# Attention: turned probabilities leave PSUM in nine pieces of four blocks per head, with another order of row tiles

**Profile.** How to read it: one execution, slowest core, us unless ns; L and a number is a source line. 1 busy time by engine, 2 the same in 40 slices (tenths; PEclk the granted TensorE clock), 3 DMA queues, 4 the chain that set the end, 5 groups by cost and what they waited for, 6 DMA issues and landing times.

```text
span 960.9 us, 17257 instructions
## 1 busy us (share of the span) xinstructions
PE 947.5 (99%) x6406; PEld 671.3 (70%) x6406; DVE 812.9 (85%) x1410; ACT 575.2 (60%) x1076; POOL 353.1 (37%) x393
## 2 busy tenths in 40 slices
PE   9999999999999999999999999998999999999998
PEld 8788544444688887644457999996788888887443
DVE  5798899899865579988887899998999999998763
ACT  6443544424434454454646888866899989997230
POOL 0002233222000002235412577875652478894220
PEclk9999999999999999999999999999999999999999
DMA  9320422111054422332123264566676775460231
GB/s 305 45 61 23 110 77 56 44 45 45 1 175 155 152 67 67 107 112 58 31 72 111 89 205 150 204 181 176 119 163 145 171 150 122 82 179 2 88 110 65
DMA packets 165347, 103.74 MB, mean 108 GB/s; under 512 B 75272, under 2 KB 149520, under 8 KB 165008
## 3 DMA queue, kind: packets, MB, share of 16 engines
q1 hardware_dynamic: 159216, 102.25, 38.0%
q10 hardware_dynamic: 6048, 0.39, 0.5%
HBM read 56.48 MB, written 29.36 MB: 89 GB/s over the span
## 4 chain that ended last, share of the span: by engine, by line
PE 72%; DVE 19%; POOL 3%; issue 3%; ACT 2%; DVEq 0%; POOLq 0%; ACTq 0%
PE banks L111 19%; PE banks L113 19%; PE banks L112 19%; PE banks L2728 7%; PE banks L2746 2%; PE banks L2748 2%; PE banks L2747 2%; DVE heads_y L2480 1%; POOL heads_prod L2616 1%; DVE heads_x L2476 1%; DVE heads_x L2475 1%; DVE front_lt L1223 1%; DVE heads_ss L2522 1%; PE banks L2756 1%; DVE front_l L1223 1%
## 5 line engine op out<-in xcount | busy, mean ns | idle before, releaser
L2497 DVE TENSOR_TENSOR heads_pt_lo<-banks,heads_pt_hi 128x512 f16<-128x512 f32 (+2 forms) x192 | 102.1, 554 | 10.8 <-ACT heads_pt_hi L2360 7.8
L2360 ACT ACTIVATE heads_pt_hi<-banks 128x512 f16<-128x512 f32 (+2 forms) x192 | 89.1, 487 | 9.1 <-PE banks L2728 8.9
L2748 PE MATMUL banks<-heads_v,heads_pt_lo 128*128 128x64 f16 x576 | 71.1, 194 | 0.0
L2747 PE MATMUL banks<-heads_v,heads_pt_hi 128*128 128x64 f16 x576 | 71.0, 194 | 0.0
L2489 DVE CUSTOM_DVE_ANT_0 heads_probs_big<-banks,heads_mask,score_scale 128x1024 f32<-128x1024 f32 (+1 forms) x64 | 68.6, 1072 | 2.9 <-PE banks L113 2.7
L2746 PE MATMUL banks<-heads_v,heads_pt_hi 128*128 128x64 f16 x576 | 70.9, 194 | 0.0
L2728 PE MATMUL banks<-ident,heads_probs_big 128*128 128x128 f32 x416 | 69.5, 281 | 1.2 <-ACT heads_probs_big L2351 1.1
L2351 ACT ACTIVATE heads_probs_big<-heads_probs_big,heads_neg_max 128x1024 f32<-128x1024 f32 (+1 forms) x64 | 63.4, 990 | 8.8 <-DVE heads_neg_max L2489 7.7
L111 PE MATMUL banks<-heads_k_t,heads_q_t 96*128 96x512 f16 (+2 forms) x192 | 63.0, 328 | 1.0 <-DVE heads_neg_max L2489 1.0
L111 PE MATMUL banks<-front_act_hi,front_w_hi 128*128 128x512 f32 x160 | 63.8, 399 | 0.0
L113 PE MATMUL banks<-front_act_hi,front_w_lo 128*128 128x512 f32 x160 | 62.4, 390 | 0.0
(11 more groups left out here) (489 smaller groups left out, 3114.5 us busy)
## 6 DMA issues: line engine op xcount, KB each, us to landing
qk_scratch<-heads_y SPq DMA_DIRECT2D x22, 512.0 KB, 3.7
front_x<-in_x_t SPq DMA_DIRECT2D x16, 512.0 KB, 5.3
front_raw<-in_w_in_ab SPq DMA_DIRECT2D x14, 512.0 KB, 5.1
qk_scratch<-heads_last_y SPq DMA_DIRECT2D x10, 512.0 KB, 3.8
front_w<-in_w_out_ab SPq DMA_DIRECT2D x8, 512.0 KB, 3.9
x_scratch<-front_x SPq DMA_DIRECT2D x8, 512.0 KB, 3.9
v_scratch<-heads_v SPq DMA_DIRECT2D x32, 128.0 KB, 3.0
heads_v_st<-v_scratch SPq DMA_DIRECT2D x8, 512.0 KB, 5.2
```

The costliest lines, as they stand in the source:

```text
L2360: nc.scalar.activation(pt_hi[:, q % PIECES, :width], t_ps[:, banks[("piece", n, k)] % 3, :width], ACT.Copy).then_inc(pt_high, 1)
L2497: nc.vector.tensor_tensor(pt_lo[:, q % PIECES, :width], t_ps[:, banks[("piece", n, k)] % 3, :width], pt_hi[:, q % PIECES, :width], ALU.sub ...
L2747: nc.tensor.matmul(o_part, pt_hi[:, q % PIECES, blk], v2[e][:, j, VH:], start=False, stop=False)
L2748: last = nc.tensor.matmul(o_part, pt_lo[:, q % PIECES, blk], v2[e][:, j, :VH], start=False, stop=(j == i))
```

**Starting point.**

- median of three runs: 961.5 us (960.9 to 961.76)
- profiled execution: span 960.9 us
- TensorE, VectorE, ScalarE, GpSimd busy in the span: 947.5, 812.9, 575.2, 353.1 us
- the first turning of probabilities (L2728) starts at: 661.5 us
- the last one starts at: 880.1 us
- `low` (L2497), 192 instructions: 102.1 us; 688 ns for 512 columns (96), 553 for 384 (32), 419 for 256 (32), from 279 for 128 (32)
- `high` (L2360), 192 instructions: 89.1 us; 593 ns for 512 columns, 498 for 384, 375 for 256
- turning (L2728), 576 blocks: 128x128 float32 each

**Task.**

```python
def block(i):                                   # Q_BLOCK = 128 queries
    start = i * Q_BLOCK
    qb = lax.dynamic_slice_in_dim(q, start, Q_BLOCK, axis=1)
    s = jnp.einsum('bqhd,bkhd->bhqk', qb, k, preferred_element_type=jnp.float32) * scale
    q_idx = start + jnp.arange(Q_BLOCK)
    s = jnp.where(k_idx[None, :] <= q_idx[:, None], s, -jnp.inf)
    p = jax.nn.softmax(s, axis=-1)
    return jnp.einsum('bhqk,bkhd->bqhd', p.astype(v.dtype), v)
```

**Change tried.** Pieces are listed by hand for one head: nine pieces of four blocks, in which a tile's last blocks may share a piece with the next tile's. A pair in the list is (place in the order, block). The order of the tiles becomes 7, 3, 5, 1, 6, 0, 4, 2, and the places of the outputs follow it. A shared piece is turned in the step of its later tile. All pieces are 512 columns wide, before 512, 384, 256 or 128.

```diff
--- before.py
+++ after.py
@@ -46,7 +46,11 @@
 SCALE = float(QKH) ** -0.5
 MASKED = -1e30
 PAIRS = HEADS // 2
-ORDER = (7, 3, 6, 2, 5, 1, 4, 0)
+ORDER = (7, 3, 5, 1, 6, 0, 4, 2)
+PIECE_BLOCKS = ([(0, j) for j in range(4)], [(0, j) for j in range(4, 8)], [(1, j) for j in range(4)],
+                [(2, j) for j in range(4)], [(2, 4), (2, 5), (3, 0), (3, 1)],
+                [(4, j) for j in range(4)], [(4, 4), (4, 5), (4, 6), (5, 0)],
+                [(6, j) for j in range(4)], [(6, 4), (7, 0), (7, 1), (7, 2)])
 BLK = 2 * P
 UP = 2.0 ** 12
 TINY = 1e-30
@@ -2174,16 +2178,22 @@
     def tile_of(n):
         return divmod(n, NT)[0], ORDER[n % NT]
 
-    def pieces(i):
-
-        return [range(b, min(b + 4, i + 1)) for b in range(0, i + 1, 4)]
-
-    PER_HEAD = sum(len(pieces(i)) for i in range(NT))
-
-    def piece_no(n, k):
+    PER_HEAD = len(PIECE_BLOCKS)
+
+    def pieces_at(n):
 
         h, p = divmod(n, NT)
-        return PER_HEAD * h + sum(len(pieces(ORDER[x])) for x in range(p)) + k
+        return [PER_HEAD * h + x for x, blocks in enumerate(PIECE_BLOCKS) if blocks[-1][0] == p]
+
+    def blocks_of(q):
+
+        h, x = divmod(q, PER_HEAD)
+        return [(NT * h + p, j) for p, j in PIECE_BLOCKS[x]]
+
+    def last_piece(n):
+
+        h, p = divmod(n, NT)
+        return PER_HEAD * h + max(x for x, blocks in enumerate(PIECE_BLOCKS) if any(at == p for at, _ in blocks))
 
     def turn_step(pair, c):
 
@@ -2192,9 +2202,9 @@
     banks, n_banks = {}, 0
     for n in range(N + BEHIND + TURN_LAG + 1):
         if n < N:
-            for k in range(len(pieces(tile_of(n)[1]))):
-                banks[n_banks] = (pt_low, piece_no(n, k) + 1)
-                banks[("piece", n, k)] = n_banks
+            for q in pieces_at(n):
+                banks[n_banks] = (pt_low, q + 1)
+                banks[("piece", q)] = n_banks
                 n_banks += 1
         for pair in range(PAIRS):
             for c in range(2):
@@ -2223,16 +2233,14 @@
 
     def group_tiles(tile, g):
 
-        half = 1 if g % 2 == 0 else 0
-        return tile.rearrange("p (a c b) -> p a c b", a=2, c=2)[:, :, half, :]
+        return tile.rearrange("p (a b) -> p a b", b=2)[:, :, 1 - g % 2]
 
     def pair_tiles(pair, g, e):
-        half = 1 if g % 2 == 0 else 0
-        return o_pair[:, pair % 2, :, e * VH:(e + 1) * VH].rearrange("p (a c b) d -> p a c b d", a=2, c=2)[:, :, half]
+        return o_pair[:, pair % 2, :, e * VH:(e + 1) * VH].rearrange("p (a b) d -> p a b d", b=2)[:, :, 1 - g % 2]
 
     def o_slot(i):
 
-        return i // 4 * 2 + i % 2
+        return i // 2
 
     def sync(sp):
         def load_group(g):
@@ -2351,17 +2359,14 @@
             nc.scalar.activation(row, row, ACT.Exp, bias=neg_max[:, h % 2, i:i + 1], scale=-1.0,
                                  accum_out=total[:, h % 2, i:i + 1]).then_inc(exp_done, 1)
 
-        def high(n, k):
-            width = len(pieces(tile_of(n)[1])[k]) * P
-            q = piece_no(n, k)
+        def high(q):
             act.wait_ge(pt_ready, q + 1)
             if q >= PIECES:
                 act.wait_ge(pv_done, q - PIECES + 1)
-            nc.scalar.activation(pt_hi[:, q % PIECES, :width], t_ps[:, banks[("piece", n, k)] % 3, :width],
-                                 ACT.Copy).then_inc(pt_high, 1)
+            nc.scalar.activation(pt_hi[:, q % PIECES], t_ps[:, banks[("piece", q)] % 3], ACT.Copy).then_inc(pt_high, 1)
 
         def copy_out(g):
-            act.wait_ge(pv_done, piece_no(4 * g + 3, len(pieces(ORDER[(4 * g + 3) % NT])) - 1) + 1)
+            act.wait_ge(pv_done, last_piece(4 * g + 3) + 1)
             if g >= 2:
                 act.wait_ge(o_scaled, g - 1)
             nc.scalar.activation(o_raw[:, g % 2], o_ps[:, g % 2, :, :VH], ACT.Copy,
@@ -2412,8 +2417,8 @@
         act.wait_ge(out.normed, 1)
         for n in range(N + BEHIND):
             if n < N:
-                for k in range(len(pieces(tile_of(n)[1]))):
-                    high(n, k)
+                for q in pieces_at(n):
+                    high(q)
             if n + AHEAD < N:
                 exponentials(n + AHEAD)
             if n >= BEHIND and (n - BEHIND) % 4 == 3:
@@ -2485,17 +2490,15 @@
             width = (i + 1) * P
             dve.wait_ge(s_ready, n + 1)
             if n >= 4:
-                dve.wait_ge(pt_ready, piece_no(n - 4, len(pieces(tile_of(n - 4)[1])) - 1) + 1)
+                dve.wait_ge(pt_ready, last_piece(n - 4) + 1)
             nc.vector.tensor_tensor_reduce(probs(n, 0, width), scores(i, 0, width), mask[:, S - width:],
                                            score_scale[:], 3e38, ALU.add, ALU.min,
                                            neg_max[:, h % 2, i:i + 1]).then_inc(s_free, 1)
 
-        def low(n, k):
-            width = len(pieces(tile_of(n)[1])[k]) * P
-            q = piece_no(n, k)
+        def low(q):
             dve.wait_ge(pt_high, q + 1)
-            nc.vector.tensor_tensor(pt_lo[:, q % PIECES, :width], t_ps[:, banks[("piece", n, k)] % 3, :width],
-                                    pt_hi[:, q % PIECES, :width], ALU.subtract).then_inc(pt_low, 1)
+            nc.vector.tensor_tensor(pt_lo[:, q % PIECES], t_ps[:, banks[("piece", q)] % 3], pt_hi[:, q % PIECES],
+                                    ALU.subtract).then_inc(pt_low, 1)
 
         def inverse(g):
             h = g // 2
@@ -2541,8 +2544,8 @@
             if 0 < n < N - AHEAD:
                 maxima(n + AHEAD)
             if n < N:
-                for k in range(len(pieces(tile_of(n)[1]))):
-                    low(n, k)
+                for q in pieces_at(n):
+                    low(q)
                 if n % 4 == 3:
                     inverse(n // 4)
             last_root(n)
@@ -2644,8 +2647,8 @@
             if pair >= 2:
                 pool.wait_ge(o_turned, 2 * (pair - 1))
             nc.gpsimd.tensor_tensor(
-                pair_tiles(pair, g, e), o_raw[:, g % 2].rearrange("p (a b) d -> p a b d", a=2),
-                group_tiles(inv[:, h % 2], g).unsqueeze(3).to_broadcast([P, 2, 2, VH]),
+                pair_tiles(pair, g, e), o_raw[:, g % 2],
+                group_tiles(inv[:, h % 2], g).unsqueeze(2).to_broadcast([P, 4, VH]),
                 ALU.mult).then_inc(o_scaled, 1)
 
         pool.wait_ge(joint.roped, 1)
@@ -2715,33 +2718,33 @@
                                     True, True)
             last.then_inc(s_ready, 1)
 
-        def transposes(n, k):
-            use = banks[("piece", n, k)]
+        def transposes(q):
+            use = banks[("piece", q)]
             if use == 0:
                 pe.wait_ge(out.normed, 1)
             if use in (1, 2):
                 pe.wait_ge(q_squared, UNITS - 2 + use)
-            b = bank_free(pe, ("piece", n, k))
-            if k == 0:
-                pe.wait_ge(exp_done, n + 1)
-            for r, j in enumerate(pieces(tile_of(n)[1])[k]):
+            b = bank_free(pe, ("piece", q))
+            pe.wait_ge(exp_done, blocks_of(q)[-1][0] + 1)
+            for r, (n, j) in enumerate(blocks_of(q)):
                 last = nc.tensor.transpose(t_ps[:, b, r * P:(r + 1) * P], probs(n, j * P, (j + 1) * P), ident[:])
             last.then_inc(pt_ready, 1)
 
-        def product(n, k):
-            h, i = tile_of(n)
-            e, g = h % 2, n // 4
-            q = piece_no(n, k)
-            if n % NT == 0 and k == 0:
+        def product(q):
+            first, start = blocks_of(q)[0]
+            h, g = first // NT, first // 4
+            e = h % 2
+            if first % NT == 0 and start == 0:
                 pe.wait_ge(v_low, h + 1)
-            if n % 4 == 0 and k == 0:
+            if first % 4 == 0 and start == 0:
                 if g >= 2:
                     pe.wait_ge(o_copied, g - 1)
                 else:
                     pe.wait_ge(kv_squared, UNITS - 1 + g)
             pe.wait_ge(pt_low, q + 1)
-            o_part = o_ps[:, g % 2, o_slot(i), :VH]
-            for r, j in enumerate(pieces(i)[k]):
+            for r, (n, j) in enumerate(blocks_of(q)):
+                i = tile_of(n)[1]
+                o_part = o_ps[:, g % 2, o_slot(i), :VH]
                 blk = slice(r * P, (r + 1) * P)
                 nc.tensor.matmul(o_part, pt_hi[:, q % PIECES, blk], v2[e][:, j, :VH], start=(j == 0), stop=False)
                 nc.tensor.matmul(o_part, pt_hi[:, q % PIECES, blk], v2[e][:, j, VH:], start=False, stop=False)
@@ -2798,9 +2801,8 @@
         for n in range(N + BEHIND):
             if n + AHEAD < N:
                 score_tile(n + AHEAD)
-            old = n - BEHIND
-            new_pieces = len(pieces(tile_of(n)[1])) if n < N else 0
-            old_pieces = len(pieces(tile_of(old)[1])) if 0 <= old < N else 0
+            new_pieces = pieces_at(n) if n < N else []
+            old_pieces = pieces_at(n - BEHIND) if n >= BEHIND else []
             if n == N:
                 pe.wait_ge(s_free, N - 1)
                 out_rows(0, [0])
@@ -2808,11 +2810,11 @@
                 out_rows(0, [1, 2])
```

(10 more changed lines are left out.)

**Forecast.** The prediction took TensorE's gapless matmul stream in attention as the bound: 961.5 - 1.4 (turns no longer after a product) - 0.5 (waits for the subtraction) = 959.6 us, stated as 959.5, range 958.0 to 961.0 us.

**Effect.** Change in run time: +0.39%.

The changed kernel takes 965.8 us (median of five runs, 964.65 to 966.27) against 961.67 us before (960.9 to 962.29): ratio 1.0039, 95% interval 1.0027 to 1.0051. It is slower by 4.1 us, although it has 96 instructions fewer on VectorE and ScalarE.

What follows compares the result with a forecast made beforehand.

Steps and rivals of the forecast that it cites:

- 1.4 us won from turns that no longer follow a product: TensorE, attention: three groups of turns per head no longer follow a product, 0.03 us each, 0.09 us per head, 16 heads.
- 0.5 us from waits for the subtraction: TensorE's waits for VectorE's subtraction, 1.8 us in 160 us, mostly hidden behind matmuls: 0.5 us won over the stretch, start included.
- TensorE sets the pace: Attention stretch: TensorE busy all 20 us per slice, its matmul stream without gaps, sum of spacings hardly changed.
- Neither engine sets the end, so this buys only the waits: VectorE and ScalarE in attention: 48 of 192 subtractions and copies go, winning only TensorE's waits for the subtraction, 0.5 us.
- The counter-case that I named: Shared piece waits for later tile's exponential: 0.3 us per head, 4.8 us lost, 964.9 us; called unlikely, slower by over 0.2% 0.07.

**Why the prediction was wrong.**

I forecast 959.5 us: 1.4 us won from turns that no longer follow a product, and 0.5 us from waits for the subtraction. Measured were 965.8 us against 961.67.

The main cause: ScalarE and VectorE, neither of them full, pass work to each other in a ring that is now longer than TensorE's stream. ScalarE takes the exponential of a large tile and then, in program order, copies the piece of the small tile behind it; VectorE subtracts that piece and then masks the next large tile, whose exponential ScalarE awaits. Once round takes 13.41 us in the changed kernel, with no idle time between its steps (masks of tile 7 at 800.46 and 813.87), and so the head takes 13.41 us, where TensorE without gaps needs 13.00. Shown by runs: cutting VectorE's subtraction from 512 to 128 columns in the four pieces that lie on the ring brought 960.11 us and heads of 13.00 us; the same cut in four pieces that do not lie on it left 965.07 us and 13.42 us.

The change lengthened the ring in two ways. The new order of tiles alone, with twelve pieces of their old widths, took 964.72 us against 961.85 before: 2.9 us, the larger part of the loss. There the half of the ring up to tile 6 outlasts TensorE's work beside it, by 0.10 us in a late head, and 14 heads take 192.26 us against 190.65. The wide shared pieces closed the whole ring and added the rest (14 heads 193.11 us).

Point by point:

- "TensorE sets the pace", read from 20.00 busy of 20 us, was right for the kernel before, but it says nothing of how near the next limit is. In the changed kernel TensorE still shows 19.92 and 20.00 us in the same stretches while a head loses 0.42 us, since a turn's or matmul's duration covers the gap behind it. The Trainium skill, page "Perfetto Trace Analysis", section "Identifying the Most-Contended Engine", says that the busy share of matmuls is not a good measure of how close a kernel is to its roofline. This trace agrees: busy 19.92 of 20 us with those gaps. The page's reason, that pipelined matmuls look smaller in the trace, is not what shows here: the durations overlap and cover the gaps.
- "Neither engine sets the end, so this buys only the waits", said of VectorE and ScalarE, is the step that failed. It took busy shares (18.7 and 18 to 19 of 20 us) for slack, added up each engine's work by itself, and never followed the order in which they hand it over. Fewer and wider pieces lowered both sums and lengthened the ring. Before, the pieces of the odd places were tiles 3, 2, 1 and 0 with 512, 384, 256 and 128 columns; now all four have 512. From start to start a subtraction holds VectorE about 0.61, 0.48, 0.33 and 0.20 us at these widths, and ScalarE's copies are shorter in the same way, about 0.6 down to 0.26. Together the ring grew by about 1.4 us (an estimate from those spacings), from about 12.0 us, a good 1 us under the stream, to 13.41. What was saved came off the second pieces of the large tiles, which are not on the ring.
- The Trainium skill, page "Perfetto Trace Analysis", section "Optimizing Scalar/DVE Operations", says that grouping operations helps an engine that is saturated, and that breaking them up can help where unsaturated engines cause bubbles on others. The runs agree with the second half as far as late heads go: with the wide pieces broken up into twelve again, a head took 13.22 us in place of 13.41 in the order of the change, and 13.10 in place of 13.40 with the last two pairs exchanged.
- The 1.4 us from turns that no longer follow a product came out about right, though they were not tried alone. In the kernel whose gaps were closed by the narrower subtractions, late heads take 13.00 and 13.95 us against 13.10 and 14.04 before, 0.10 and 0.09 us less where 0.09 was forecast; over 14 heads it is 189.01 against 190.65, 0.117 us per head. The changed kernel earns this too and loses it again: its 14 heads lose 0.42 and 0.16 us in turn, 4.06 us in all, less 1.64 is 2.4, and 193.11 - 190.65 = 2.46 was measured. Another 0.99 us is lost after that, where the last tiles have no more scores to hide the ring: the turns of the last large tile wait 0.77 us for its exponential (0.45 before), and with the ring's subtractions cut 0.77 of the 0.99 us was back (rest 93.03 against 93.80).
- The 0.5 us for waits on the subtraction: those waits did vanish (from 1.8 us to none in 160 us), and it was no gain, since larger waits took their place.
- The counter-case that I named, 964.9 us by 0.3 us of waiting per head, came near the measured 965.8, but for another reason. It had a shared piece wait for its later tile's exponential. The gaps stand ahead of the first turns of tiles 7 and 6, in pieces that nobody shares, and they went when only the subtractions were narrowed. That the number was near is luck.
- I passed over the order of the tiles. With the new order and twelve unshared pieces 14 heads took 192.26 us and the rest behind them 93.40: 2.2 of the 3.45 us that the changed kernel loses in these two stretches, and the sharing adds 1.25. In this order tile 6 stands behind tiles 5 and 3, and copy, exponential, copy, subtraction, mask and exponential take 5.31 us where TensorE has 5.21 us of other work. With tile 4 in that place (last pairs exchanged, twelve pieces) late heads were back at 13.10 us, but the kernel still took 964.86 us: it loses in the first heads and at the end, where TensorE waits longer than before (0.57 against 0.39 us for the subtraction ahead of one turn in two of the first heads, 0.73 against 0.45 for the exponential of the last large tile), and which part of the order costs there stays open. With the sharing in that order late heads without turned outputs took 13.40 us and the kernel 964.82, so the longer ring did not show in the whole time.

**What to carry to other kernels.**

Where two engines hand work to each other in program order, follow the ring once round: write down each step's distance from its start to the next step's, leave out the time in which a step waits for anything outside the ring, and compare the sum with the pace-setter's time per round. The period from an operation to the same one a round later will not do, since it is the same on every engine. A change that lowers both engines' busy time can still lengthen the ring, because it counts where on the ring the work lies. Keep the operations on the ring narrow; work saved beside it brought next to nothing here (965.07 us).

**What the runs showed of the hardware.**

I had not expected the granted clock at the start of attention to weigh in. In the profile of the changed kernel TensorE is busy only 0.09 of 2 us from 662 to 664 us, and then runs at half clock, 1.2 GHz, for three slices and part of a fourth (by windows; the clock is the number behind GpSimd's):

```profile
662.00:664.00 2.00, 0.09 (x1) 0.00 (x0) 1.85 (x3) 2.00 (x6) 1.76 (x2) 0.98 0.00 0
664.00:666.00 2.00, 1.92 (x7) 1.31 (x8) 2.00 (x5) 2.00 (x6) 1.92 (x3) 0.50 0.84 282
666.00:668.00 2.00, 2.00 (x9) 1.31 (x7) 1.66 (x5) 1.00 (x3) 0.48 (x1) 0.50 0.92 208
668.00:670.00 2.00, 2.00 (x31) 1.94 (x30) 1.40 (x4) 1.62 (x3) 0.00 (x0) 0.50 0.45 100
670.00:672.00 2.00, 2.00 (x24) 1.58 (x23) 0.88 (x3) 1.22 (x4) 0.00 (x0) 0.81 0.00 0
```

Before, the low clock showed in two such slices only (0.64 and 0.50), behind a TensorE that was busy 1.08 and 1.10 us of 2. How idle TensorE had been does not settle it: in the kernel whose subtractions off the ring were cut, it was busy 0.17 of 2 us there and the clock fell less (0.86, 0.50 and 0.79 in the next three slices). That kernel, which is the same up to the second head, reaches the second head's first score at 672.41 us, the changed kernel in this profile at 673.87: about 1.5 us, which other executions of the changed kernel do not all pay (spans of its five runs 962.8 to 964.5 us; the two shortest have the higher mean clock, 0.998 against 0.996).
